# Layer 2's input weights copied to bf16 in DRAM during layer 1, and loaded from there

### What is the reference?

```python
for i in range(4):
    shift, scale, gate = ada_modulation(c, w_ada[i], b_ada[i])
    h = rms_norm(x, g_norm[i]) * (1.0 + scale) + shift
    ...
    elif i == 1:                     # short gated convolution
        bg, cg, hv, z = jnp.split(h @ w_in_b, 4, axis=-1)      # w_in_b: 1024 x 8192
        ext, conv_b_new = with_history(cg * hv, hist_b, 2)
        out = (bg * causal_depthwise_conv(ext, w_conv_b) * silu(z)) @ w_out_b
    elif i == 2:                     # Conformer convolution
        a, ag, z = jnp.split(h @ w_in_c, 3, axis=-1)           # w_in_c: 1024 x 6144
        ext, conv_c_new = with_history(a * sigmoid(ag), hist_c, 30)
        y = causal_depthwise_conv(ext, w_conv_c) + b_conv_c    # 31 taps
        y = silu(layer_norm(y, ln_c_g, ln_c_b))
        out = (y * silu(z)) @ w_out_c
    ...
    x = x + gate * out
```

### What was edited?

A second DRAM tensor in bf16 takes the place of layer 2's input weights. In every second step of layer 1, GpSimd issues three DRAM-to-DRAM copies with a cast, one per tile: 24 tiles over the two groups. All loads of layer 2's input tiles read that copy, and the load of a tile first waits until all eight copies of its class (tile number modulo 3) have landed. The order of the tiles in the ring is the same.

```diff
     w_dram["wpv"] = nc.dram_tensor("w_fold", [8, 128, 2048], BF16).ap()
+    w_dram["cin2"] = w_dram["in2"]
+    w_dram["in2"] = nc.dram_tensor("w_in_cb", [24, 128, 2048], BF16).ap()
...
                 if nxt[0] == "wpv":
                     h.wait_ge(landing("folded%d" % (nxt[1] % 2)), 16 * (4 - nxt[1] // 2))
+                if nxt[0] == "in2":
+                    h.wait_ge(landing("narrow%d" % (nxt[1] % 3)), 128)
                 i = ring.slot(nxt)
                 h.dma_start(out=ringT[:, i * 2048:(i + 1) * 2048], in_=w_dram[nxt[0]][nxt[1]]).then_inc(ring.sem[i], 16)
...
+        def narrow(i):
+
+            for b in range(3):
+                h.dma_start(out=w_dram["in2"][3 * i + b], in_=w_dram["cin2"][3 * i + b]).then_inc(landing("narrow%d" % b), 16)
...
         def phase1(g):
             for it in range(8):
                 for b in (1, 2, 3, 0):
                     refill(("in1", b * 8 + it, g))
+                if it % 2:
+                    narrow(4 * g + it // 2)
```

### Where does the old version spend its time?

One profiled execution on the slowest core, in us unless ns is written; L12 is line 12 of the kernel. 1 busy time (PEld: TensorE's weight loads), 2 busy tenths in 40 slices (PEclk: granted clock), 3 DMA queues, 4 the chain that ended last, 5 costly groups with the idle time before them and its releaser, 6 DMA issues.

```text
span 2159.9 us, 39058 instructions; the slowest of 8 cores (2147.3 to 2159.9 us)
## 1 busy us (share of the span) xinstructions
PE 2067.3 (96%) x15797; PEld 1290.7 (60%) x15797; DVE 1043.3 (48%) x1522; ACT 660.2 (31%) x892; POOL 360.1 (17%) x669
## 2 busy tenths in 40 slices
PE   3999999999999999999999998999998999999997
PEld 1645666456666666666666665566664666666664
DVE  3445150552554544555545332655333757747646
ACT  3255302543011112111120333551444622222341
POOL 1012101110011000011101653013651100100100
PEclk8999999999999999999999999999999999999998
DMA  9836548064366664377644996476986543633724
GB/s 211 151 110 98 98 79 145 13 118 75 53 106 101 102 100 78 68 117 112 105 78 80 200 198 138 97 131 127 210 187 142 113 93 69 117 69 69 151 52 158
DMA packets 92993, 244.04 MB, mean 113 GB/s; under 512 B 17040, under 2 KB 40976, under 8 KB 92560
## 3 DMA queue, kind: packets, MB, share of 16 engines
q0 software_dynamic: 57040, 192.60, 50.8%
q1 hardware_dynamic: 35232, 48.28, 8.2%
q10 hardware_dynamic: 544, 0.66, 0.1%
HBM read 344.92 MB, written 13.76 MB: 166 GB/s over the span
## 4 chain that ended last, share of the span: by engine, by line
PE 87%; DMA 4%; ACT 3%; DVE 3%; issue 2%; POOL 1%; SPq 0%; DVEq 0%; ACTq 0%; POOLq 0%
PE ps L395 75%; PE ps L511 4%; PE ps L659 3%; PE ps L823 3%; DMA ring<-w_ada 1%; PE ps L632 1%; DMA tmp<-tmp 1%; ACT ysT L1046 1%; DMA ring<-w_in_a 1%; ACT tmp L929 1%; PE ps L546 1%; DMA xa_sb<-xa 1%; PE ps L425 0%; PE ps L443 0%; PE ps L667 0%
## 5 line engine op out<-in xcount | busy, mean ns | idle before, releaser
L395 PE MATMUL ps<-hT,ring 128*128 128x352 bf16 (+1 forms) x8448 | 1293.6, 314 | 15.4 <-ACT tmp L929 4.9
L395 PEld LDWEIGHTS ps<-hT,ring 128*128 128x128 bf16 x8448 | 823.5, 98 | 477.8 <-issue 33.2
L395 PE MATMUL ps<-ysT,ring 128*128 128x352 bf16 (+1 forms) x2688 | 410.6, 313 | 8.3 <-DVE xb_sb L1600 3.9
L395 PEld LDWEIGHTS ps<-ysT,ring 128*128 128x128 bf16 x2688 | 260.2, 97 | 158.4 <-issue 15.4
L1789 POOL DMA_DIRECT2D tmp<-tmp x320 | 161.5, 561 | 101.3 <-PE ps L667 61.1
L511 PE MATMUL ps<-ring,hT 128*128 128x512 bf16 x544 | 120.2, 379 | 0.0
L1439 DVE TENSOR_TENSOR tmp<-tmp,ps 128x1074 bf16<-128x1074 f32 (+3 forms) x64 | 42.5, 707 | 158.1 <-PE ps L395 154.7
L1382 DVE TENSOR_TENSOR tmp<-tmp,ps 128x1074 f32<-128x1074 f32 (+3 forms) x64 | 42.5, 706 | 145.0 <-PE ps L395 136.9
L987 ACT ACTIVATE tmp<-ps 128x1074 f32<-128x1074 f32 (+1 forms) x32 | 33.9, 1060 | 252.5 <-PE ps L395 252.5
L1595 DVE SCALAR_TENSOR_TENSOR xa_sb<-ps,modT,xa_sb 128x1074 f32<-128x1074 f32 (+1 forms) x32 | 42.5, 1327 | 121.4 <-PE ps L395 121.4
L1025 ACT ACTIVATE tmp<-ps,cst_sb 128x16 bf16<-128x16 f32 (+2 forms) x160 | 56.1, 444 | 122.4 <-PE ps L659 122.4
(11 more groups left out here) (191 smaller groups left out, 1718.9 us busy)
## 6 DMA issues: line engine op xcount, KB each, us to landing
ring<-w_in_b POOLq DMA_DIRECT2D x64, 512.0 KB, 6.6
ring<-w_ada POOLq DMA_DIRECT2D x48, 512.0 KB, 5.6
ring<-w_in_a POOLq DMA_DIRECT2D x48, 512.0 KB, 13.1
ring<-w_in_c POOLq DMA_DIRECT2D x48, 512.0 KB, 6.6
ring<-w_in_d POOLq DMA_DIRECT2D x24, 512.0 KB, 5.8
tmp<-tmp POOLq DMA_DIRECT2D x160, 69.4 KB, 4.7
tmp<-tmp POOLq DMA_DIRECT2D x160, 67.5 KB, 5.5
ysT<-tmp SPq DMA_DIRECT2D x64, 132.0 KB, 5.4
```

What stands on the lines that cost most here:

```text
L395: ins = h.matmul(PSB[:, 3 * sl + n, 0:W], lhsT=lw, rhs=rh[:, n * W:(n + 1) * W], start=(first and k == 0), stop=(last and k == len(pairs_) ...
```

### How fast was the old version?

| | |
|---|---|
| time, median of 3 runs | 2159.53 us |
| the profiled execution's own time | 2161.45 us |
| its span on the slowest core (5) | 2159.9 us |
| spans of the 8 cores | 2147.3 to 2159.9 us |
| TensorE busy | 2067.3 us, 96% |
| GpSimd busy | 360.1 us, 17% |
| moved by the core's DMA | 244.04 MB, 113 GB/s |
| HBM read / written | 344.92 MB / 13.76 MB |

### What did the forecast say?

The prediction took TensorE to bound the kernel where the change acts. Copies at about nothing and 4 us gained from earlier shifts took 2159.5 to 2155.5 us, stated as 2156, between 2144 and 2172 in 8 of 10 cases.

### Did it help?

The kernel needs nearly the same time, 0.24% less.

The kernel takes 2154.58 us (median of 17 runs) against 2159.74 us for the kernel before: a ratio of 0.9976 with a 95% interval of 0.9967 to 0.9985, 5.2 us less. The ratios and intervals are those on record; they are not the quotients of these medians.

The account below looks back on a forecast made before the run.

Parts of the forecast that it names:

- Layer 2's loads, however crowded, do not hold TensorE up: Layer 2's convolution stretch: TensorE is busy for all of 60 us although the DMA engines are at 1.00.
- transfers reach the end only at the last convolution tiles of each group: Last convolution tiles: TensorE idle about 10 us of 60, clock 0.91; 5.1 us in both groups put down to shifts.
- The copies cost about nothing on the path: Layer 1's queue: 24 added copies fit in the room left by a DMA share of 0.58, costing about nothing.
- three in one queue were to take about 21 us: Layer 1: copies landing like loads, in about 7 us, hold the queue about 21 us, eight times in 580 us.
- The ring: Layer 1's input tiles: two steps deep at about 29 us a step, so tiles behind a copy still come in time.
- The way to 2240 us: Layer 1: 20 us copies hold the queue 60 us, eight stalls of some 10 us; slower by over 2%: chance 0.08.
- A load should land in 4.2 us instead of 6.6: Layer 2's input loads: without float32 reads each lands in 4.2 us, like one from the bf16 fold tensor, not 6.6.
- The shifts that share the queue come about 2 us earlier: Each group's last convolution in layer 2: shifts in the loads' queue come about 2 us earlier.
- at most the 5.1 us of waits goes: Last convolutions of both groups: the gain is at most TensorE's 5.1 us of waits for shift transfers.
- the sum is a gain of 4 us: Whole kernel: 2159.5 - 4 = 2155.5 us, stated as 2156 us.

### Why was the prediction right?

The main cause: two of the 24 input tiles of layer 2, loaded just ahead of the last convolution's shift transfers in each group (small SBUF-to-SBUF transfers that TensorE's convolution waits for), kept those transfers from landing in time. As bf16 copies the two loads landed in 4.6 us instead of 9.3 (core 5, g = 0), GpSimd's ten shifts beside them in 3.9 us instead of 8.8, SyncE's six in 4.5 instead of 8.9, and TensorE's waits for shifts fell from 5.1 to 1.5 us, with none left at the last convolutions. With only these two tiles copied and read as bf16 the kernel took 2155.1 us, with all 24 copied and only the other 22 read as bf16 2158.3 us, with all 24 copies made but none read 2160.1 us; the kernel before takes 2159.9 us, and with the whole change 2154.6 us.

- **Layer 2's loads, however crowded, do not hold TensorE up; transfers reach the end only at the last convolution tiles of each group.** Right. In the stretch where the DMA share fell from 1.00 to 0.79 TensorE was busy for 60 of 60 us before and after. On core 5 the convolution of g = 0 went from 144.1 to 140.3 us and that of g = 1 from 141.5 to 140.2 us, together 5.2 us, and the wait that went with it stood at the last convolution tile. That the metric fell by 5.2 us as well is chance: core 5's whole span fell by 12.3 us, 3.1 of them before its first convolution of layer 2. Over the 8 cores the mean span fell by 4.7 us, and 3.8 of these are in the two convolutions.
- **The copies cost about nothing on the path.** Right, with a rougher ride for what stands behind the copies. At 7 us each, three in one queue were to take about 21 us; the longest landing of a copy was 20.2 us on the slowest core, so this was near. But the input tiles issued right behind three copies landed in up to 31.4 us on that core, where the longest was 18.1 us before, and the modulation tiles in a median of 16.1 us instead of 5.5 (core 5). The ring of 8 tile slots, two steps of about 29 us deep, covered that too: TensorE was busy for 578.42 of layer 1's 580 us before, after, and with the copies alone. The way to 2240 us, copies of 20 us each one after the other, did not come about.
- **A load should land in 4.2 us instead of 6.6, as one from the bf16 fold tensor does.** Right: 4.3 us.
- **The shifts that share the queue come about 2 us earlier; at most the 5.1 us of waits goes; the sum is a gain of 4 us.** Right in sign and near in size, 5.2 us measured, but with luck. The 2 us came from the loads' median over the whole layer, 6.6 us, which hides the 9.3 us of the two that count: GpSimd's shifts landed 4.9 us sooner after their issue at the last convolution of g = 0 and 2.8 us sooner at that of g = 1. Nor was it only the shifts of the loads' own queue: SyncE's landed 4.4 and 3.3 us sooner, and before, one of them was the last to land in 12 of 16 cases (8 cores, two groups). And a wait is not all that goes with a gap: before, the convolution's 64 matmuls behind it took 2.77 us, now 1.92, and the granted clock from 1330 to 1340 us was 0.83 and is 1.00, between its levels of 1.2 and 2.4 GHz before and at the upper one after. The 5.1 us was therefore no upper bound on that core: from its first convolution of layer 2 to its end it took 9.2 us less. The mean of the 8 cores over the same stretch fell by 4.3 us only, because before, the convolution of g = 0 took 143.5 to 144.4 us on four cores and 141.0 to 141.6 us on the other four, now 140.3 us on all: four cores had less to gain. The metric is the slowest core's time, and in the profiled execution after the change the slowest was the core that came latest to layer 2's convolution (1193.9 us from its own first instruction, the earliest 1188.7).

The order in one queue is not the whole of it. With the float32 loads kept and issued after the shifts, the wait for the shifts fell to 0.6 us on the slowest core, but the kernel took 2164.1 us: the loads then ran beside the gathers of the convolution's output, which SyncE issues, and those landed in 10.2 us. On the same core they took 8.5 us in the kernel before, where ScalarE did not wait for them, and 3.6 us with the change. With the loads moved, ScalarE waited 8.7 us for one gather in g = 0, and TensorE waited 9.0 us for ScalarE in the two groups together. The section "Issuing engines are not separate DMA queues" of the Trainium skill's page "DMA: Bandwidth & Descriptors" says that transfers of all issuing engines run on the same 16 DMA engines and interleave. The trace agrees: SyncE's shifts went from 8.9 to 4.5 us when GpSimd's loads became short.

Whether the loads are short because half the bytes are read from DRAM or because no cast is made was not tried.

### What carries over to other kernels?

When transfers fill the DMA engines, look for the one place where a small transfer stands in the chain of waits, and for the large loads issued within a few microseconds of it; shortening those two loads gave nearly all that shortening 24 gave. Take the landing times at that place: the median over the stage hid both the two slow loads and, behind the copies, the slowest tiles. Moving a load out of the way of one small transfer can put it in the way of the next, which an earlier wait had hidden, so check what is issued after it, on every queue. Work moved into a stage where the compute engine is busy and the ring has a step of slack can be free even if its transfers land three times later.

### What was not expected of the hardware?

Two loads of 1 MB of float32 (512 KB as bf16 in SBUF) slowed the small transfers of another engine's queue as much as those of their own: at the last convolution before the change SyncE's six shifts landed in 8.9 us and GpSimd's ten in 8.8 us, against 3.8 and 3.0 us for the tile before it, with no load beside them. The cores were not alike before: the wait for the shifts was 4.2 to 5.2 us on cores 1, 3, 5 and 7 and 2.6 to 3.4 us on the others; after the change no core waited more than 1.5 us, and the spread of the spans fell from 12.6 to 5.6 us (2147.3 to 2159.9, then 2146.6 to 2152.2). The odd cores were also the four that came latest to layer 2's convolution (1193.0 to 1193.6 us from their own first instruction, the others 1189.3 to 1190.7). With the copies alone, and with all but the two tiles read as bf16, the four cores with the longest convolution of g = 0 were again the four that came to it latest. Why this is so was not tried.
